# Sample queries for the first tile alone, the other three behind the second half's gates

**Profile.** The page is one execution under the profiler, slowest core; times in us unless marked ns, Lnnn a source line. Parts: engine busy times, 40 slices in busy tenths (PEclk is TensorE's granted clock), DMA queues, the critical chain, the costliest instruction groups (busy, mean ns, idle before and its releaser), DMA issues.

```text
span 4684.2 us, 53526 instructions
## 1 busy us (share of the span) xinstructions
PE 3037.0 (65%) x19247; PEld 1666.1 (36%) x19247; DVE 2957.9 (63%) x6792; ACT 682.3 (15%) x1419; POOL 2562.7 (55%) x2570
## 2 busy tenths in 40 slices
PE   8878788856656666555554698886675565443435
PEld 3544346534432222332321343573443322111111
DVE  0259886686556754565568687767755677666653
ACT  0221360111001000110010205311100101100000
POOL 0005565356656654565556655543565666777775
PEclk9888898878877788677776789998887786655655
DMA  9558779799999999999999886887999999999998
GB/s 291 176 167 326 244 265 366 259 327 398 395 390 376 385 392 388 363 403 401 400 386 374 305 313 219 319 303 245 388 399 382 380 389 372 409 408 403 409 409 328
DMA packets 591415, 1622.55 MB, mean 346 GB/s; under 512 B 52064, under 2 KB 218544, under 8 KB 589874
## 3 DMA queue, kind: packets, MB, share of 16 engines
q0 software_dynamic: 368640, 1342.34, 74.9%
q1 hardware_dynamic: 221938, 276.62, 17.3%
q10 hardware_dynamic: 576, 0.16, 0.0%
HBM read 1616.16 MB, written 2.79 MB: 346 GB/s over the span
## 4 chain that ended last, share of the span: by engine, by line
DMA 36%; PE 26%; DVE 18%; POOL 9%; issue 6%; ACT 2%; DVEq 2%; SPq 1%; PEldq 0%; POOLq 0%; ACTq 0%; PEld 0%
DMA rows<-in_peer_u_dram,idx 27%; PE ps L1068 8%; DVE rows L2439 7%; POOL rows L2562 7%; PE ps L1075 4%; DMA ring<-in_w_in_dram 3%; DMA ring<-in_w_ada_dram 3%; PE ps L1038 2%; POOL work L2562 2%; PE ps L1585 2%; PE ps L1323 2%; DMA rows<-in_peer_v_dram,work 1%; PE ps L1178 1%; DVE work L2483 1%; DMA work<-in_peer_v_dram,work 1%
## 5 line engine op out<-in xcount | busy, mean ns | idle before, releaser
L2562 POOL DMA_INDIRECT rows<-in_peer_u_dram,idx x1280 | 1316.5, 1028 | 1465.8 <-DVE dots L2439 877.4
L2439 DVE CUSTOM_DVE_ANT_0 rows<-rows,ps 128x1024 f32<-128x1024 f32 x1024 | 1242.7, 1220 | 1038.7 <-DMA rows<-in_peer_u_dram,idx 1012.5
L2562 POOL DMA_INDIRECT rows<-in_peer_v_dram,work x586 | 555.2, 947 | 287.7 <-issue 146.2
L1585 PE MATMUL ps<-rows,work 128*32 128x256 f32 x4688 | 468.3, 498 | 332.7 <-DMA rows<-in_peer_v_dram,work 299.4
L1068 PE MATMUL ps<-h_s,ring 128*128 128x256 f32 (+1 forms) x1792 | 488.4, 435 | 62.6 <-DMA ring<-in_w_in_dram 62.6
L2562 POOL DMA_INDIRECT work<-in_peer_v_dram,work x438 | 414.4, 946 | 178.5 <-issue 104.3
L1585 PE MATMUL ps<-work 128*32 128x256 f32 x3504 | 354.5, 498 | 229.1 <-DMA work<-in_peer_v_dram,work 218.0
L1068 PEld LDWEIGHTS ps<-h_s,ring 128*128 128x128 f32 x1792 | 360.8, 203 | 192.4 <-issue 77.7
L2562 POOL DMA_INDIRECT rows<-in_peer_v_dram,idx x256 | 275.9, 1078 | 160.5 <-DVE work L2483 86.9
L1585 PEld LDWEIGHTS ps<-rows,work 128*32 128x32 f32 x4688 | 153.1, 130 | 568.9 <-issue 483.1
L2439 DVE CUSTOM_DVE_ANT_0 rows<-rows,h_p 128x1024 f32<-128x1024 f32 x256 | 312.5, 1223 | 58.9 <-DMA rows<-in_peer_u_dram,idx 37.0
(11 more groups left out here) (294 smaller groups left out, 3620.8 us busy)
## 6 DMA issues: line engine op xcount, KB each, us to landing
ring<-in_w_in_dram SPq DMA_DIRECT2D x92, 1024.0 KB
ring<-in_w_ada_dram SPq DMA_DIRECT2D x48, 1024.0 KB
ring<-in_peer_wq_dram SPq DMA_DIRECT2D x48, 1024.0 KB
ring<-in_w_out_dram SPq DMA_DIRECT2D x24, 1024.0 KB
rows<-in_peer_u_dram,idx POOLq DMA_INDIRECT x1280
ring<-in_tables_dram SPq DMA_DIRECT2D x10, 1024.0 KB
rows<-in_peer_v_dram,work POOLq DMA_INDIRECT x586
ring<-in_w_branch_c_dram SPq DMA_DIRECT2D x16, 512.0 KB
```

The source lines that it names most:

```text
L1585: mm = pe.matmul(y_acc[to:to + TOKENS, cols], diag[:, (at_n % DIAGS), :], row[:, cols], start=opens(e, part), stop=e >= EXPERTS - QUADS, s ...
L2439: dve.tensor_tensor_reduce(rows[:, s, :], rows[:, s, :], tok, 1.0, 0.0, ALU.mult, ALU.add, dots[:, e:e + 1]).then_inc(rows_u_free, 1)
L2562: pool.indirect_dma_start(to, None, table, bass.IndirectOffsetOnAxis(ap=at_e, axis=0)).then_inc(came, 16)
```

**Starting point.**

| | before |
|---|---|
| median of 3 runs | 4685.77 us (4683.2 to 4691.21) |
| profiled execution, its time | 4686.35 us |
| profiled execution, its span | 4684.2 us |
| PE busy | 3037.0 us (65%) |
| DVE busy | 2957.9 us (63%) |
| POOL busy | 2562.7 us (55%) |
| ACT busy | 682.3 us (15%) |
| moved over DMA | 1622.55 MB, mean 346 GB/s |
| chain that ended last | DMA 36%, PE 26%, DVE 18%, POOL 9%, issue 6% |

**Task.**

```python
def peer_ffn(h, w_q, sub_keys, u_tab, v_tab):
    tok = h.reshape(-1, D)
    q = (tok @ w_q).reshape(T, PEER_HEADS, 2, PEER_KEY_DIM // 2)
    s = jnp.einsum('thsk,snk->thsn', q, sub_keys)
    sv, si = lax.top_k(s, PEER_TOPK)                  # 16 of 128 keys, 8 heads, 2 sides
    cand_s = (sv[..., 0, :, None] + sv[..., 1, None, :]).reshape(...)
    cand_i = (si[..., 0, :, None] * N_KEYS + si[..., 1, None, :]).reshape(...)
    top_s, top_pos = lax.top_k(cand_s, PEER_TOPK)     # 16 of 256 pairs
    idx = jnp.take_along_axis(cand_i, top_pos, axis=-1)
    g = jax.nn.softmax(top_s, axis=-1)
    # a block of 128 tokens, 128 experts each
    a = gelu(einsum('tkd,td->tk', u_tab[idx], tok))
    return einsum('tk,tkd->td', g * a, v_tab[idx])

def trunk_layer(x, cond, lp, ctx_kv, rope):
    ...
    merged = ga * (ya @ w_branch_a) + gb * (yb @ w_branch_b) + gc * (yc @ w_branch_c)
    x = x + g1 * (merged @ w_out)
    h2 = rms_norm(x, norm2) * (1.0 + sc2) + sh2
    return x + g2 * peer_ffn(h2, peer_wq, sub_keys, peer_u, peer_v)
```

**Change tried.** The sample queries are split as tile 0 and tiles 1, 2, 3 instead of 0, 1 and 2, 3. The queries of the second part wait for the second gates. The copies of the parked key scores and their slots are gone: VectorE searches each score where TensorE left it. The slots of the queries, of the second gates and of the selection parts of groups 4 to 7 (tile 1) are others. `peer_wq` is still loaded twice a layer.

```diff
-QUERIES_S = [[Inst("Q", l, True, tiles) for tiles in HALVES] for l in range(LAYERS)]
+QUERIES_S = [[Inst("Q", l, True, tiles) for tiles in ((0,), (1, 2, 3))] for l in range(LAYERS)]
...
-PARKED = 1
-PARK_SLOTS = {41 + 10 * _c: _c for _c in range(GROUPS)}
...
-    first, step = {0: (FIRST_SLOT, 1), 1: (1, 2), 2: (12, 5), 3: (38, 5)}.get(group, (PER_GROUP * group - 46, 6))
+    first, step = {0: (FIRST_SLOT, 1), 1: (1, 2), 2: (12, 5), 3: (38, 5), 4: (97, 5), 5: (122, 5), 6: (147, 5),
+                   7: (175, 6)}.get(group, (PER_GROUP * group - 46, 6))
...
-        steps = [(FIRST_SLOT, PLACE[q0, ("pqb", 1, 0)]), (FIRST_SLOT + 2, PLACE[q0, ("pqt", 1, 0)]),
-                 (FIRST_SLOT + 3, PLACE[q0, ("pqb", 0, 1)]), (-1, PLACE[q0, ("key", 0, 1)]),
-                 (6, PLACE[q0, ("pqb", 0, 2)]), (10, PLACE[q0, ("key", 0, 2)]), (20, PLACE[q0, ("pqb", 0, 3)]),
-                 (30, PLACE[q0, ("key", 0, 3)]), (36, PLACE[q0, ("key", 1, 3)])]
+        steps = [(FIRST_SLOT, PLACE[q0, ("pqb", 0, 1)]), (FIRST_SLOT + 2, PLACE[q0, ("pqb", 0, 2)]),
+                 (-1, PLACE[q0, ("key", 0, 1)]), (2, PLACE[q0, ("pqb", 0, 3)]), (6, PLACE[q0, ("key", 0, 2)]),
+                 (10, PLACE[q0, ("key", 0, 3)])]
...
-        over(g1, 37, 170)
-        over(q1, 171, 240)
+        over(g1, 12, 84)
+        over(q1, 85, 172)
...
-                    if n >= 2 and i.sample and turns[n - 1][0] == PARKED:
-                        yield PLACE[i, ("key",) + turns[n - 1]]
-                        park(*turns[n - 1])
...
-                if i.sample and j == PARKED:
-                    continue
                 yield PLACE[i, ("key", j, c)]
                 best_keys(i, j, c)
...
-                    if n in PARK_SLOTS:
-                        best_keys(QUERIES_S[l][0], PARKED, PARK_SLOTS[n])
```

More of the change, by code:

```diff
@@ L733, in build @@
                 v.gate_y = [view(13056 + n * BANK, 2, width) for n in range(2)]
-        parks = [view(1024, BANK), view(1536, BANK)] + [h_p[:, 4 * n:4 * n + 4, :].rearrange("p a b -> p (a b)")
-                                                          for n in range(2)]
         def at(i):
@@ L1416, in queries @@
                 v, turns = at(i), i.query_turns()
-                mixed = GATES_S[i.l][HALVES.index(i.tiles)] if i.sample else PROMPTS[i.l]
+                mixed = GATES_S[i.l][QUERIES_S[i.l].index(i)] if i.sample else PROMPTS[i.l]
                 def rows_of(j):
@@ L1777, in take_turned @@
                     took(act.copy(v.pqs[:, QUERY_NTH[i, j, c] % 2, :], a[:, :]), i, ("pqt", j, c))
[L1779 to L1783, removed]
                 yield PLACE[i, ("pqb",) + turns[0]]
@@ L1794, in queries @@
                     take_rows(*turns[n])
-                    if n >= 2 and i.sample and turns[n - 1][0] == PARKED:
-                        yield PLACE[i, ("key",) + turns[n - 1]]
-                        park(*turns[n - 1])
                 yield PLACE[i, ("pqt",) + turns[-1]]
                 take_turned(*turns[-1])
-                if i.sample and turns[-1][0] == PARKED:
-                    yield PLACE[i, ("key",) + turns[-1]]
-                    park(*turns[-1])
             def sample_attention(i):
@@ L2206, in best_keys @@
             def best_keys(i, j, c):
[L2208 to L2213, removed]
+                v, a = at(i), full(i, ("key", j, c))
                 src = [a[:, k * P:(k + 1) * P] for k in range(4)]
@@ L2225, in best_keys @@
                     ins = dve.max_index(place[:, 0:8], value[:, 0:8], src[k])
-                if not parked:
-                    took(ins, i, ("key", j, c))
+                took(ins, i, ("key", j, c))
                 dve.drain()
```

**After the run.** About level: a run takes 0.25% more time than it did.

| | before | changed |
|---|---|---|
| median of 15 runs each, us | 4685.48 (4675.21 to 4691.21) | 4696.46 (4686.72 to 4705.59) |
| profiled execution, its time | 4686.35 | 4688.21 |
| its span | 4684.2 | 4686.1 |
| ACT busy | 682.3 | 670.3 |
| DVE busy | 2957.9 | 2958.5 |

The ratio is 1.0025, with a 95% interval of 1.0018 to 1.0032: 11 us more. The profiled execution of the changed kernel is one of its fastest, and the two spans differ by 1.9 us only, so the difference has to be looked for stretch by stretch. One execution can differ from the next of the same kernel by more than the 11 us.

The account below looks back on a forecast made before the run. DMA was taken to set the pace from about 980 us, DVE just before. Weights pulled forward (-10 us) plus one search (+5.4) gave -4.6 us a layer, about -9 in two: 4677 us, 8 in 10 between 4655 and 4706.

Parts of the forecast that it names:

- the bytes stay and slots are paced by DMA: Sample slots from about 980 us: DMA sets the pace, share 0.98 to 1.03, 367 to 399 GB/s; bytes unchanged.
- 4 MB of weights a layer come earlier, by slot 18: Start of sample slots: earlier query turns and second-half gates load 4 MB more weights by slot 18, where DMA has room.
- this saves 10 us a layer: DMA-bound stretch behind the start: 4 MB less at 0.4 MB per us takes out 10 us a layer.
- the extra search costs 5.4 us a layer: Stretch set by DVE: one more top-key search, moved from slot 30 to slot 10, adds 5.4 us a layer.
- the four ScalarE copies are off the path: ScalarE: four copies a layer removed, 0.58 us each, on an engine with slack; nothing gained on the path.
- the start of the row phase stays: Row phase: its start hangs on the same DVE selection chain as before and should not move.
- The rival, twelve close searches in slots 85 to 172, 4720 us: Slots 85 to 172: search bursts empty the four-row ring, DMA idles; 8 x 2.7 us a layer lost; slower overall 0.26.

**Why the prediction was wrong.**

The forecast was 4677 us, 9 us faster; measured were 4696.46 us, 11 us slower than 4685.48 (ratio 1.0025, 1.0018 to 1.0032).

**The main cause** of the slowdown is the start of each layer's sample slots (a slot's time runs from the start of its dot product on VectorE to the start of the next). Slots 0 to 20 take 60.4 and 60.6 us in the two layers instead of 55.2 and 56.6, 9.2 us of the 11; the slots behind them add 0.4 us in sum. VectorE sets that stretch (56.18 busy of 60.4 us), and the change does three things in it. It puts one more 5 us key search there: slots 1 to 12 take 36.05 and 36.48 us with it, against 30.61 and 30.67 before. It begins the gates of tiles 2 and 3 at slot 12: slots 12 to 20 take 17.7 and 17.5 us, and 15.1 and 14.8 with the gates begun at slot 22. And it takes away a wait of VectorE for TensorE in slot 0, which gives back 2.8 and 4.3 us. One search put into slot 10 of the kernel before, and nothing else, made it 4694.51 against 4685.99 us. Making gates and queries as dense as in the change with the start left alone gave 4689.33 us, not told from no change. But taking a load out of the changed kernel's start did not give the time back. With the search moved to slot 30 it took 4695.24 us: TensorE, with gates from slot 12, was then busy 20.91 of the 21.5 us of slots 12 to 20. With the gates begun at slot 22 and still done by slot 84 it took 4713.40 us: the start was 5.3 us shorter in the two layers, and the slots behind lost more.

**Where the forecast missed.** It had priced the start at 5.4 us a layer, 10.8 in sum, and 9.2 were measured. It had counted on 20 us back in the slots behind, and there nothing came: 0.4 us more instead of 20 less.

- **That the bytes stay and slots are paced by DMA:** true of the bytes, 1622.5 MB in both. But the pace is not one number. Slots 0 to 241 of layer 0 ran at 367 GB/s instead of 379.
- **That 4 MB of weights a layer come earlier, by slot 18:** right in size. By slot 20, 3.5 and 3.0 MB more had moved in the two layers, even ahead of slot 0, where 20.2 MB moved in 80 us instead of 16.2.
- **That this saves 10 us a layer, since packed gates and light slots cancel at one bandwidth:** this is the step that failed. Slots 20 to 241 had 6.1 and 5.3 MB less to move, but their rates were 368, 374 and 397 GB/s in layer 0, where they had been 391, 384 and 389. At the rates of the kernel before, their bytes would have taken 665 and 663 us; they took 682 and 671, so about 25 us in two layers went to the lower rate. In layer 1 these slots did end 5.6 us shorter; in layer 0 they took 1.4 us more, and the slots from 241 to 255, with bytes put off until then, 4.6 us more. Packing as such does cancel when only the gates are packed and the start is left alone: gates in slots 37 to 109 instead of 37 to 170 gave 4682.35 against 4685.99 us. With the queries packed as well it was 4689.33 us. In the change the gates begin at slot 12, inside a stretch that other engines set, and must be done by slot 84, since tile 1's queries now wait for them. Begun at slot 22, in 62 slots, they cost 17 us more than in 72 (4713.40 against 4696.46 us).
- **That the extra search costs 5.4 us a layer:** right in size. In the changed kernel slots 0 to 12 are 5.5 and 5.8 us longer with the search than without it (42.7 and 43.1 against 37.2 and 37.3). The forecast left out the 2.6 us a layer that gates cost in the start, and the 2.8 and 4.3 us of the wait that goes; that its 5.4 us a layer lie near the measured 5.2 and 4.0 is in part luck.
- **That the four ScalarE copies are off the path:** nothing contradicts it. ACT is busy 12 us less and the kernel is slower.
- **That the start of the row phase stays:** slot 0 begins at 924.7 against 928.5 us and at 3197.9 against 3195.6, within what equal programs vary.
- **The rival, twelve close searches in slots 85 to 172, 4720 us:** right in direction, wrong in place. These slots took 274.9 and 266.2 us against 270.3 and 271.2, at 374 GB/s against 384 in layer 0, so they lost rate, but nothing like the 21.6 us a layer that the rival counted. Dense queries added to dense gates took 4689.33 instead of 4682.35 us; 8 of the 11 times of the first lie above all of the second.

What stays open is why the slots behind slot 20 ran at a lower rate: how the 25 us split between the packed searches, the gates packed ahead of a deadline and the order in which TensorE does its work. The norm that TensorE waits for behind the gates is not enough: that wait was 17.1 us in the run with only the gates dense, which lost nothing, and 13.8 us in the changed kernel. No run moves the selection parts of tile 1, or only loads the weights earlier. And the times of one kernel's executions spread over 11 to 22 us.

**What to carry to other kernels.**

Bytes pulled forward pay only if the engines that set the earlier stretch have room: here 3.5 and 3.0 MB came earlier in the two layers, a 5 us search and a block of matmuls in a stretch that VectorE sets cost 9.2 us, and the slots behind, at a lower rate, gave nothing back in sum. Before moving work, note for each stretch which engine is busy nearly all the time (VectorE 37.24 of 40 us here), and add the moved work's time to that engine. Then measure the rate of the stretch that is to become shorter, and do not carry it over from before. Packing work ahead of a deadline is not free either: when gates had to be done by slot 84, 62 slots for them instead of 72 cost 17 us, though 72 instead of 133 had cost nothing where the gates began at slot 37 and nothing waited for them before slot 171. The Trainium skill, page Perfetto Trace Analysis, section Optimization Strategy, says that performance may be improved by interleaving stretches with different limits. Here it went both ways. Gates of the DMA-paced stretch, moved into the stretch that VectorE sets, made slots 12 to 20 take 17.7 us instead of 15.1 in layer 0; yet with slot 84 as the end in both, the kernel that begins them at slot 12 took 4696.46 us and the one that begins them at slot 22 took 4713.40 us.

**What was not expected of the hardware.**

- DMA share says little of DMA pace: 0.99 went with 368 GB/s in one stretch (slots 20 to 85 of the changed kernel) and with 384 in another, and 1.01 with 397.
- The slots with next to no weights to load (172 to 241 of the changed kernel) ran at 397 GB/s, with PE at a granted clock of 0.55, so mostly at the lower of its two levels (1.2 GHz), and PE busy 71.24 of 175.3 us. Nothing suggests that the low clock cost time there, since PE had slack; no run shows it by itself.
- A single order of instructions couples engines both ways: in the changed kernel with the search moved to slot 30, PE idled 14.15 us for VectorE's indices, and then 16.90 us of gate matmuls and more stood ahead of a branch that VectorE waited 3.70 us for.
